# A two-layer streaming encoder: the gated MLP computed v half first, with its norm and mixing placed between the matmuls of the u half

## What was changed

The weight columns are rolled so that the first 8 input tiles make v and the last 8 make u, and the two halves of the buffer change places. The norm of v, its transposes and the spatial mixing are issued between the u tiles. The bias is added in PSUM and the product with u read from there. The high and low parts of the product for group g have buffers of their own (`oh`, `ol`), split among ScalarE, GpSimd and VectorE. In all norms ScalarE takes the root from PSUM with scale and bias; in five norms the reciprocal is written to PSUM and read there. The first norm of d is applied after the norm of v of g. In the lead of layer 0 the early gathered steps stand at other places (57 in all before and after), the rank and index matmuls of the second chunk at earlier tiles, and the extra work inside the top-k (`after`) one loop later. GpSimd zeroes `acc` before its first gathers.

```diff
 COLS = {"d": slice(0, TD), "g": slice(TD, T)}
 CHUNKS = {"d": DC, "g": GC}
 AT = (
-    [("mid1", 3), *[(f"two{k}", 2) for k in range(3)], ("mix", 1), *[(f"add{m}", 1) for m in range(7)], ("mid2", 4),
+    [("mid1", 3), ("two", 1), *[(f"add{m}", 1 + (m in (0, 2, 4))) for m in range(7)], ("mid2", 4),
      *[(f"top{m}", 1) for m in range(8, HP)],
-     ("sel3", 3), ("sel4", 3), *[(f"hot{m}", 1 + (m % 4 == 0)) for m in range(LEAD)]],
+     ("sel3", 3), ("sel4", 3), *[(f"hot{m}", 1 + (m % 4 == 0 or m in (6, 10, 14))) for m in range(LEAD)]],
     [*[(f"att{n}", 2) for n in (3, 7, 11, 16)], *[(f"add{m}", 1) for m in range(7)], ("mid1", 4),
      *[(f"top{m}", 1) for m in range(8, HP)],
      ("sel2", 3), ("sel3", 3), ("sel4", 3), *[(f"hot{m}", 1 + (m % 4 == 0)) for m in range(LEAD)]])
...
+IN_BANK = ("n0g", "n0d", "n1g", "n2g", "n4g")
+GROUP_OF = {n: APPLY[a] for n, a in (("n0g", "mix0g"), ("n0d", "mix0d"), ("n1g", "vg"), ("n2g", "ffn0g"), ("n4g", "ffn1g"))}
...
+        oh = at_("oh", 92160, [P, DT, TG_], F32R)
+        ol = at_("ol", 186368, [P, DT, TG_], F32R)
...
-        uT = {k: v[:, 0:DT, :] for k, v in uv.items()}
-        vT = {k: v[:, DT:2 * DT, :] for k, v in uv.items()}
+        vT = {k: v[:, 0:DT, :] for k, v in uv.items()}
+        uT = {k: v[:, DT:2 * DT, :] for k, v in uv.items()}
...
+        def low_out(eng, q, done):
+
+            eng.wait_ge(xh_done, DT * PARTS["out"] + q + 1)
+            eng.tensor_tensor(ol[:, q, :], vT["g"][:, q, :], oh[:, q, :].bitcast(F32), ALU.subtract).then_inc(done, 1)
...
@@ TensorE @@
+            def turned(grp, n):
+
+                c = CHUNKS[grp][n]
+                for q in range(2):
+                    b = 4 + q
+                    pe.wait_ge(free[b], BASE[f"vtr{grp}"][b] + n)
+                    for k in range(4):
+                        dt = 4 * q + k
+                        pe.wait_ge(nv_done, DT * APPLY[f"v{grp}"] + dt + 1)
+                        mm = pe.transpose(bank[b][0:TCS[c], P * k:P * k + P], vT[grp][:, dt, span(grp, c)],
+                                          ident[:, :])
+                    mm.then_inc(full[b], 1)
+
+            def spatial(grp, groups):
+
                 pe.wait_ge(vnat_done, 1 + (grp == "d"))
                 pe.wait_ge(ws_masked, 1)
-                for q in range(GROUPS):
+                for q in groups:
                     b = 4 + q % 4
                     pe.wait_ge(free[b], BASE[f"mix{grp}"][b] + q // 4)
                     for n, c in enumerate(CHUNKS[grp]):
                         mm = pe.matmul(bank[b][:, span(grp, c)], vn[grp][0:TCS[c], n, P * q:P * q + P],
                                        ws[0:TCS[c], q, 0:TCS[c]], start=(n == 0), stop=True, skip_group_check=True)
                     mm.then_inc(full[b], 1)
-                added(f"out{grp}", f"n2{grp}", "out", vT["d"], (mixu_done, GROUPS))
+
+            def gmlp_g():
+
+                for m in range(2 * DT):
+                    tile_g("ing", m, "mix0", (lambda: norm_sum("n1g", DT - 1)) if m == DT else None)
+                    if 4 <= m < 8:
+                        for dt in (2 * m - 8, 2 * m - 7):
+                            norm_sum("n0d", dt)
+                    if 1 <= m < DT:
+                        norm_sum("n1g", m - 1)
+                    if 10 <= m < 13:
+                        turned("g", m - 10)
+                    if m in (13, 14):
+                        spatial("g", range(4 * (m - 13), 4 * (m - 12)))
+                added("outg", "n2g", "out", None, None)
+
+            def gmlp_d():
+
+                for m in range(2 * DT):
+                    tile_d("ind", m, xd, (nv_done, DT * APPLY["mix0d"]),
+                           (lambda: gathered_index(0, 0, (1,))) if m == 6 else None)
+                    if m == 4:
+                        second_rank(0, 0)
+                    if m == 5:
+                        gathered_index(0, 0, (0,))
+                    if 1 <= m <= DT:
+                        norm_sum("n1d", m - 1)
+                    if m == 9:
+                        second_rank(0, 1)
+                    if m == 10:
+                        gathered_index(0, 1)
+                    if m == 12:
+                        turned("d", 0)
+                        turned("d", 1)
+                    if m in (14, 15):
+                        spatial("d", range(4 * (m - 14), 4 * (m - 13)))
+                added("outd", "n2d", None, vT["d"], (mixu_done, GROUPS))
...
@@ ScalarE @@
             def root(name):
 
                 cols = COLS[name[-1]]
-                act.wait_ge(var_done, NORM[name] + 1)
-                act.activation(rstd[:, cols], rstd[:, cols], ACT.Sqrt).then_inc(std_done, 1)
+                b, n = NBANK[name], SIZE[name[-1]]
+                act.wait_ge(full[b], BASE[name][b] + 1)
+                act.activation(rstd[:, cols], bank[b][:, 0:n], ACT.Sqrt, bias=eps[:, :],
+                               scale=1.0 / D).then_inc(std_done, 1)
...
+            def gate_tile(grp, m):
+
+                b, n = m % 4, SIZE[grp]
+                act.wait_ge(full[b], BASE[f"in{grp}"][b] + m // 4 + 1)
+                act.activation(uv[grp][:, m, :], bank[b][:, 0:n], ACT.Gelu_apprx_tanh).then_inc(free[b], 1)
+
...
+            def high_out(groups):
+
+                for q in groups:
+                    act.wait_ge(mixu_done, q + 1)
+                    act.activation(oh[:, q, :], vT["g"][:, q, :], ACT.Copy).then_inc(xh_done, 1)
+
+            def gmlp_g():
+
                 for m in range(2 * DT):
...
+                    if m == DT:
+                        root("n1g")
+                    gate_tile("g", m)
+                    if m == 2 * DT - 1:
+                        high_out(range(4, GROUPS))
+                    if m < DT:
+                        square_v("g", m)
+                    ahead("ing", m)
+                    if 3 <= m < 7:
                         if m == 3:
...
+                            act.wait_ge(xd_in, 16 * DT)
+                        for dt in (2 * m - 6, 2 * m - 5):
+                            square("n0d", h[:, dt, COLS["d"]], dt)
+                    if m == DT:
+                        root("n0d")
+                    if 10 <= m < 13:
+                        natural("g", m - 10)
+                    if m == 14:
+                        high_out(range(4))
                 act.wait_ge(free[4], BASE["vtrg"][4] + len(GC))
                 act.wait_ge(vnat_done, 1)
                 act.dma_start(gv, vn["g"][0:DEC, 2, :]).then_inc(out_done, 16)
...
                squares_of_h("n2g", "outg")
...
+            def gmlp_d():
+
+                for m in range(2 * DT):
+                    gate_tile("d", m)
+                    if m < DT:
+                        square_v("d", m)
+                    if m == 3:
+                        gate_exp(0, 0)
+                    if m == 8:
+                        gate_exp(0, 1)
+                    if m == 9:
+                        root("n1d")
+                    if m == 11:
+                        weights_at(0, "mid1")
+                    if m == 12:
+                        natural("d", 0)
+                        natural("d", 1)
+                    if m == 14:
+                        weights_at(0, "two")
+                squares_of_h("n2d", "outd")
...
@@ VectorE @@
-            def variance(name):
-
-                b, cols, n = NBANK[name], COLS[name[-1]], SIZE[name[-1]]
-                dve.wait_ge(full[b], BASE[name][b] + 1)
-                dve.tensor_scalar(rstd[:, cols], bank[b][:, 0:n], 1.0 / D, EPS, ALU.mult, ALU.add).then_inc(var_done, 1)
-
             def inverse(name):
 
                 k, b, cols = NORM[name], NBANK[name], COLS[name[-1]]
                 dve.wait_ge(std_done, k + 1)
-                dve.reciprocal(rstd[:, cols], rstd[:, cols]).then_inc(rstd_done, 1)
+                out = scale_of(name) if name in IN_BANK else rstd[:, cols]
+                dve.reciprocal(out, rstd[:, cols]).then_inc(rstd_done, 1)
                 dve.wait_ge(rstd_done, k + 1)
-                dve.nop().then_inc(free[b], 1)
-
-            def stats(name):
-
-                variance(name)
-                inverse(name)
-
-            def apply(gi, grp, src, out, part=None, pieces=range(DT)):
-
+                if name not in IN_BANK:
+                    dve.nop().then_inc(free[b], 1)
+
+            def scale_of(name):
+
+                return bank[NBANK[name]][:, 0:SIZE[name[-1]]]
+
+            def release(name):
+
+                dve.nop().then_inc(free[NBANK[name]], 1)
+
+            def apply(gi, grp, src, out, part=None, pieces=range(DT), norm=None):
+
+                in1 = rstd[:, COLS[grp]] if norm is None else scale_of(norm)
                 for dt in pieces:
-                    dve.scalar_tensor_tensor(out=out(dt), in0=src(dt), scalar=gain[:, gi, dt:dt + 1],
-                                             in1=rstd[:, COLS[grp]], op0=ALU.mult, op1=ALU.mult).then_inc(nv_done, 1)
```

(128 more changed lines are left out.)

103 lines of the change are left out of this document (37 added, 66 removed).

## What the kernel has to compute

```python
def rms_norm(x, g):
    y = xf * lax.rsqrt(jnp.mean(xf * xf, axis=-1, keepdims=True) + EPS)
    return (y * g.astype(jnp.float32)).astype(x.dtype)

def gmlp_mix(xn, w_in, g_v, w_s, b_s, w_out):
    hmid = jax.nn.gelu(xn @ w_in)                 # (L, 1024) @ (1024, 2048)
    u, v = jnp.split(hmid, 2, axis=-1)
    v = rms_norm(v, g_v)
    ...
    mixed = jnp.einsum('gij,bnjgc->bnigc', ws, vb) + b_s[:, :lc].T[None, None, :, :, None]
    out = u * mixed.reshape(B, L, D_GATE)
    return out @ w_out, v

def peer_ffn(xn, w_q, sub_keys, exp_u, exp_v):
    ...
    q = (xb @ w_q).reshape(blk, PEER_HEADS, 2, D_HALF)
    sc = jnp.einsum('thpd,hpnd->thpn', q, sub_keys)
    top_s, top_i = lax.top_k(sc, PEER_TOPK)       # then the best 16 of the 16 x 16 sums
    ...
    act = jax.nn.gelu(jnp.einsum('thkd,td->thk', exp_u[idx], xb))
    w = gate * act
    return jnp.einsum('thk,thkd->td', w, exp_v[idx])

# trunk, each layer
h = h + mix(rms_norm(h, norm_mix[l]))
h = h + peer_ffn(rms_norm(h, norm_ffn[l]), ...)
```

## Baseline

| | |
|---|---|
| runs of the kernel | 3144.28, 3138.45, 3132.91 us (median 3138.45) |
| profiled execution | 3128.67 us, span 3126.9 us |
| mean granted clock of TensorE | 0.959 |
| busy: TensorE, VectorE, ScalarE, GpSimd | 2918.8 (93%), 2452.2 (78%), 793.5 (25%), 1023.0 (33%) us |
| moved by DMA | 1042.97 MB, mean 334 GB/s |

### One profiled run, no edit

The page is one execution under the profiler, slowest core; times in us unless marked ns, Lnnn a source line. Parts: engine busy times, 40 slices in busy tenths (PEclk is TensorE's granted clock), DMA queues, the critical chain, the costliest instruction groups (busy, mean ns, idle before and its releaser), DMA issues. The chain is left out here.

```text
span 3126.9 us, 46521 instructions
## 1 busy us (share of the span) xinstructions
PE 2918.8 (93%) x17342; PEld 2556.9 (82%) x17342; DVE 2452.2 (78%) x5319; ACT 793.5 (25%) x2326; POOL 1023.0 (33%) x840
## 2 busy tenths in 40 slices
PE   8898999999999999987888978989999999999977
PEld 7797789888888888876667957879888888888865
DVE  2377899988888888887644777998888888888868
ACT  5332222211121211211354352222111111212112
POOL 5533222322233333333365321222223333333322
PEclk9898999999999999999999979989999999999989
DMA  5327778899999999999622258778999999999997
GB/s 186 102 89 289 306 300 319 349 421 422 421 422 422 416 422 419 418 410 422 230 92 75 93 190 319 283 293 312 422 422 421 422 421 418 421 415 416 413 421 289
DMA packets 159964, 1042.97 MB, mean 334 GB/s; under 512 B 18480, under 2 KB 23920, under 8 KB 44096
## 3 DMA queue, kind: packets, MB, share of 16 engines
q0 software_dynamic: 92160, 671.13, 52.6%
q1 hardware_dynamic: 63648, 357.59, 29.4%
q10 hardware_dynamic: 4000, 12.36, 1.0%
HBM read 1033.28 MB, written 7.86 MB: 333 GB/s over the span
## 5 line engine op out<-in xcount | busy, mean ns | idle before, releaser
L738 PE MATMUL bank<-a,V 128*128 128x256 f32 x4096 | 927.9, 386 | 62.6 <-DVE a L1656 51.2
L725 PE MATMUL bank<-xd,U 128*128 128x256 f32 x4096 | 939.0, 389 | 3.7 <-DMA U<-uvd 3.7
L738 PEld LDWEIGHTS bank<-a,V 128*128 128x128 f32 x4096 | 791.2, 194 | 182.6 <-issue 55.7
L1325 POOL DMA_INDIRECT gata<-uvg,idxg x428 | 496.3, 1159 | 1257.2 <-DVE acc L1673 1197.1
L725 PEld LDWEIGHTS bank<-xd,U 128*128 128x128 f32 x4096 | 789.3, 195 | 112.0 <-DMA U<-uvd 4.7
L1665 DVE CUSTOM_DVE_ANT_0 gata<-gata,xrow 128x1024 f32<-128x1024 f32 x428 | 522.2, 1220 | 222.2 <-DMA gata<-uvg,idxg 220.3
L1112 ACT ACTIVATE act<-dot 128x1 f32<-128x1 f32 x640 | 129.5, 202 | 1672.8 <-DVE dot L1665 1672.7
L1673 DVE SCALAR_TENSOR_TENSOR acc<-gata,wgt,acc 128x1024 f32<-128x1024 f32 x428 | 547.7, 1280 | 2.5 <-ACT wgt L1114 2.3
L1325 POOL DMA_INDIRECT gatb<-uvg,idxg x212 | 251.0, 1184 | 522.6 <-DVE acc L1673 513.1
L1665 DVE CUSTOM_DVE_ANT_0 gatb<-gatb,xrow 128x1024 f32<-128x1024 f32 x212 | 258.7, 1220 | 107.7 <-DMA gatb<-uvg,idxg 106.7
L712 PEld LDWEIGHTS bank<-B,oneA 128*128 128x128 f16 x4096 | 279.3, 150 | 29.9 <-issue 12.8
(11 more groups left out here) (198 smaller groups left out, 2441.3 us busy)
## 6 DMA issues: line engine op xcount, KB each, us to landing
U<-uvd SPq DMA_DIRECT2D x128, 1024.0 KB
V<-uvd SPq DMA_DIRECT2D x128, 1024.0 KB, 9.0
raw<-lin SPq DMA_DIRECT2D x152, 512.0 KB, 3.6
gata<-uvg,idxg POOLq DMA_INDIRECT x428, 14.7
hsp<-h ACTq DMA_DIRECT2D x2, 2304.0 KB, 14.8
hx<-hsp SPq DMA_DIRECT2D x2, 2304.0 KB, 16.9
gatb<-uvg,idxg POOLq DMA_INDIRECT x212, 14.7
sk_g<-skT ACTq DMA_DIRECT2D x2, 1024.0 KB, 4.9
```

Of the source, the lines that this page charges most:

```text
L725: mm = pe.matmul(bank[s][:, TD * t:TD * t + TD], U[:, s, o:o + P], xd[:, k, :], start=(t == 0 and k == 0), stop=(k == DT - 1), skip_group_ ...
L738: mm = pe.matmul(bank[b][:, TD * (d % 2):TD * (d % 2) + TD], V[:, s, o:o + P], a[:, s, TD * k:TD * k + TD], start=(first and k == 0 and d ...
L1325: pool.indirect_dma_start(row(l, s), None, uvg[l], bass.IndirectOffsetOnAxis(idxg[:, s:s + 1], 0)).then_inc(g_in[s % SLOTS], 16)
```

## Measured

Change in run time: -1.0%.

The changed kernel takes 3102.65 us (median of 4 runs, 3099.71 to 3106.15) against 3135.68 us for the kernel before (4 runs), a ratio of 0.9895 with a 95% interval of 0.9865 to 0.9925. The two profiled executions differ by 29 us (3128.67 and 3099.71 us): that of the kernel before lies 7 us under its median, that of the changed kernel 3.

A forecast was written before the change was run, and what follows sets the result against it. The prediction took one chain in layer 0's gated MLP, from last input tile to output matmul, to set the time while TensorE waits. Sum: 8 + 15.5 + 2 - 4 - 3.5 = 18 us, so 3120 us, range 3107 to 3134.

The forecast's parts named there:

- the exposed chain: Layer 0's gated MLP, last input tile through norm, transposes and mix to output matmul: about 8 and 15.5 us exposed.
- the tails: Last products of the mix and their split into two parts stay exposed: 2 us for each group, 4 in all.
- the steps behind the MLP: Three gathered steps moved behind the dense MLP into the one-hot builds: 7.5 us more VectorE work, half counted, 3.5 us.
- The exposed chain of the first group: First token group in layer 0's MLP: 5.9 us TensorE idle plus 2 lost to low clock, about 8 us exposed.
- The dense group: Dense group's chain in layer 0's MLP: 6.5 + 4.1 us idle plus 5 lost to low clock, about 15.5 us.
- The reciprocal left in PSUM: Norms: keeping the reciprocal in PSUM should move nothing.
- The root from PSUM: Other norms: removes the 0.49 us scaling from each, about four on the path, 2 us gained.
- the gain goes through the expert stage: Expert stage behind the dense MLP keeps its work and only starts earlier, so the gain should reach the end.
- The other side: VectorE bounds the lead, moved steps and earlier selections delay TensorE: 3150 us; chance of slower 0.05.

## Review

### Why the forecast had the right sign and the wrong size

18 us were forecast and 33 measured. The main cause is the one forecast: with the v half first, the chain from the norm of v over its transposes to the token mixing runs beside the u tiles instead of behind the last input tile. With u first again, the norms in their old order and all else kept as changed, the kernel took 3127.2 us, 24.5 us more than the 3102.7 of the changed kernel; about 4 of them are a token mix that was slower there than in the kernel before. The 33 us split otherwise than the sum had them, and the step that failed is the price of the exposed chain, which was read from TensorE's idle time. Three terms beside it were mis-sized: the tails and the steps behind the MLP, charged with 7.5 us, and the zeroing, which was left out.

**The exposed chain of the first group was taken as 8 us, less 2 for a tail. The gain there was 12.6 us, of which 1.4 were lost again before the dense MLP.** The output matmul of that group starts at 95.2 us instead of 107.8, and the dense input matmul at 216.2 instead of 227.4. The forecast read the loss from TensorE's idle time (5.9 us) and a low clock on 4 us of work. TensorE's busy time in such a chain holds waiting and slow clock as well. The same transposes, by TensorE's groups in the first 130 us of the kernel before and then of the changed one (busy us, mean ns of one, idle before):

```profile
L582 PE MATMUL bank<-ident,uv_g 128*128 128x128 f32 x16 | 5.4, 447 | 4.1 <-DVE uv_g L1424 4.1
...
L582 PE MATMUL bank<-ident,uv_g 128*64 128x128 f32 x8 | 2.1, 421 | 0.0
```

```profile
L584 PE MATMUL bank<-ident,uv_g 128*128 128x128 f32 x16 | 2.1, 272 | 0.0
L584 PE MATMUL bank<-ident,uv_g 128*64 128x128 f32 x8 | 1.0, 272 | 0.0
```

They were busy for 7.5 us before and are for 3.1 now: 4.4 us that no idle column showed, beside the 4.1 us of idle. The granted clock was 0.52 while they ran, and 1.00 in the changed kernel. The distance from the last input tile to the output matmul, less the work in it at full speed, would have given the term: that distance was 23.9 us before, and by the starts of its matmuls the same work (eight sums, 24 transposes, 48 mixes) takes 11.7 us in the changed kernel, which leaves 12.2. The tail did not show: TensorE idled 0.7 us at the start of this output matmul and not at all at that of the dense one.

**The dense group was taken as 15.5 us less 2. It was 16.5 us, with 2.1 lost again behind it: near in size, but for two reasons, of which the forecast named one.** From its first input tile to its output matmul it took 87.9 us before and 71.4 after. With u first again it took 81.9, so the overlap is worth 10.5, less than forecast, and that the size comes out near is luck. The other 6.0 come with the placement of the gathered steps: with u first in both kernels and the steps moved, the time from the last input tile to the first transpose fell from 13.0 to 6.0 us, and the mix grew by 1.0. That kernel also has the new norms and the new mix, so the placement is read from the trace. In the kernel before, ScalarE had to weight them in its queue between the activations of the MLP, each after VectorE's dot product. The kernel before, timeline of ScalarE and TensorE at the end of the dense input:

```profile
286.69 3.62 PE L524 MATMUL bank<-xd,raw 128*128 128x256 f32 x16
...
296.43 0.20 ACT L1112 ACTIVATE act<-dot 128x1 f32<-128x1 f32 x1 [2.20 <-DVE dot L1665]
...
297.58 0.36 ACT L976 ACTIVATE uv_d<-bank 128x256 f32<-128x256 f32 x1
...
297.73 2.07 PE L541 MATMUL bank<-g,ones 128*128 128x256 f32 x4 [4.37 <-ACT g L931]
```

The last input tile was done at 290.3 us and its activation began at 297.6, 7 us late; the sum of squares waited for it. With u first and the steps moved, it began 0.9 us after its tile. With three of the moved steps put back before the dense mix, 4.7 us came back in this stretch and 6.5 in all (3109.2 us), there through VectorE's queue. How the 6.0 us divide between the two queues was not separated.

**The three steps behind the MLP were charged with 3.5 us. They cost nothing that shows.** From the first expert matmul to the first expert sum both kernels take 160.4 us. With the three steps taken out of the builds it took 162.5, and 162.0 to 162.8 in six other kernels that have them. VectorE's share in those builds is near full, but that is no wait of TensorE: a cost needs a wait that ends in it. Three more steps went beside the dense output tiles, which the sum left out. There VectorE came 2.3 us late to the last residual add, and TensorE waited 2.2 us that it did not wait before, which is the size of the loss after the dense MLP. No run moved these steps alone.

**The reciprocal left in PSUM was to move nothing. It is worth 9.8 us: with it back in SBUF the kernel took 3112.5 us.** The forecast looked at the old place of the gains, where they took 3.79 us with nothing of GpSimd's beside them. Moved beside the u tiles, they meet GpSimd's splitting of the next weights. With both operands in SBUF the eight gains took 10.19 us there, with the reciprocal in PSUM 3.76. The parts do not add: undone one at a time, the overlap, the operand in PSUM, three of the steps and the zeroing cost 24.5, 9.8, 6.5 and 2.3 us, 43 in all where the whole change brings 33. A likely reason is that without the overlap there is little for the operand to protect; no kernel had both undone.

**The root from PSUM was to bring 2 us.** With all norms as before the kernel took 3111.6 us, no more than with the reciprocal alone undone. Single norms show about 0.5 us, the scaling that is gone. The dense MLP took 74.0 us with all norms as before and 71.4 with the reciprocal alone undone, but that was back at the first expert matmul.

**GpSimd's zeroing was left out of the sum.** In layer 1 it fell into the dense attention, where a 0.29 us scaling of VectorE lasted 3.3 us and ended with it. With only the zeroing put back, that attention took 59.5 us again instead of 56.9, and the kernel 3105.0 us.

**That the gain goes through the expert stage held:** 25.6 us at its first matmul, and 24.6 at its last sum. The other side, VectorE as the bound of the lead, came about only in the 2.2 us at the end of the dense output. A few of the 33 us cannot be given a place: the profiled executions differ by 29, of which 2.6 in the dense attention and 2.1 spread over the rest of layer 1, and medians carry the scatter of the clock in a stretch that the change leaves alone (106 us at a granted clock of 0.92 to 0.94, 114 at 0.82).

### What to carry to other kernels

Where a norm or another chain over several engines stands between two matmul stages, compute the half that needs it first and the half that doesn't behind it, and price the gain by the distance from the last matmul of one stage to the first of the next, not by idle time. Before moving VectorE's work beside other work, look at what GpSimd does there, and keep one of its two operands in PSUM. Look for an in-order queue that is late for a short task because a longer chain's small tasks stand ahead of it.

### What was not expected of the hardware

- A VectorE multiplication with both tensor operands in SBUF (128x320, float32) took 1.27 us on average beside GpSimd's SBUF to SBUF subtraction (eight in 10.19 us), and 0.47 with one operand in PSUM (eight in 3.76 us), of which 2.41 us beside the same kind of subtraction.
- Beside a GpSimd memset of 128x3072 (2.68 us) a VectorE scaling of 128x128 lasted 3.3 us instead of 0.29, and it and the two instructions behind it ended with the memset.
- The same kernel stretch of 106 us, unchanged by the edit, took 114 us in one execution, at a granted clock of 0.82 instead of 0.92 to 0.94.
